# First norm's scale and shift computed in four feature quarters on VectorE, with weight chunks between them

### What is the reference?

```python
c_act = jax.nn.silu(c)
mod = c_act @ ada_w[i] + ada_b[i]                  # 1024 -> 6 * 1024
shift_t, scale_t, gate_t, shift_c, scale_c, gate_c = [m[:, None, :] for m in jnp.split(mod, 6, axis=-1)]
h = rmsnorm(x, norm_g[i, 0]) * (1.0 + scale_t) + shift_t
...
q, k, v, r, a_lr = jnp.split(h @ w_in, [hk, 2 * hk, 2 * hk + D_MODEL, 2 * hk + 2 * D_MODEL], axis=-1)
log_a = jax.nn.log_sigmoid((a_lr @ w_a2 + b_a).astype(f32)) / GLA_TAU
```

### What was edited?

Shift and scale are made in four quarters of 256 features, both by VectorE, in steps of 2 x 256 columns; their rows are loaded by quarter and by half of the depth. After each quarter TensorE sums over partitions, VectorE finishes shift and scale, ScalarE writes that quarter of h, and TensorE multiplies a value chunk and a slice of the queries (all 512 query columns, two of the eight row blocks). ScalarE copies three quarters of the transposed x out of PSUM ahead. The keys are accumulated in banks 6 and 7 instead of 4 and 5. The rotary angles and their sine are made later, after the first scores. Chunk numbers change, since the two query chunks are loaded as four half chunks.

```diff
+            def early_load(n):
+                rows = slice((n % 2) * 512, (n % 2 + 1) * 512)
+                features = slice((n // 2) * 256, (n // 2 + 1) * 256)
+                for i, part in enumerate((SC_T, SH_T)):
+                    src = ada_d[part * D:(part + 1) * D, features][rows]
+                    sp.dma_start(early[n][:, i, :, :], src.rearrange("(k p) f -> p k f", p=P)).then_inc(early_in[n], 16)
...
+            for j in range(4):
+                if j:
+                    early_load(2 * j)
+                early_load(2 * j + 1)
...   # then value chunk gv(j), then the query slice gq(j), 512 columns of both stored chunks
```

ScalarE:

```diff
+            def norm_quarter(b):
+                act.wait_ge(quarter_mod, b + 1)
...
+                for j in range(2):
+                    kt = 2 * b + j
+                    last = act.activation(h32[:, kt, :], h32[:, kt, :] if b else ps[:, 4, j * T:(j + 1) * T],
+                                          ACT.Identity, bias=mod[:, SH_T * KT + kt:SH_T * KT + kt + 1],
+                                          scale=gsc[:, kt:kt + 1])
+                if b:
+                    ac.inc(last)
+                    act.wait_ge(act_chain, ac.n)
+                    last = act.activation(h_hi[:, 2 * b:2 * b + 2, :], h32[:, 2 * b:2 * b + 2, :], ACT.Copy)
+                last.then_inc(hh_done, 1)
...
+            for j in range(1, 4):
+                norm_quarter(j)
+                hi(gv(j))
+                hi_half(gq(j))
```

VectorE:

```diff
+            def quarter_steps(j, half):
+                if half == 0 and j >= 2:
+                    dve.wait_ge(quarter_mm, j - 1)
+                dve.wait_ge(early_in[2 * j + half], 32)
+                sums = acc[:, (j % 2) * 512:(j % 2 + 1) * 512].rearrange("p (i f) -> p i f", i=2)
+                for k in range(4 * half, 4 * half + 4):
+                    tile = early[2 * j + half][:, :, k % 4, :]
+                    if k == 0:
+                        last = dve.tensor_scalar(sums, tile, csil[:, 0:1], None, ALU.mult)
+                    else:
+                        last = dve.scalar_tensor_tensor(sums, tile, csil[:, k:k + 1], sums, ALU.mult, ALU.add)
+                    if k < KT - 1:
+                        link(last)
+                if half:
+                    last.then_inc(quarter_sum, 1)
+
+            def finish_quarter(j):
+                dve.wait_ge(quarter_mm, j + 1)
...   # three operations on 2 columns: shift, scale + 1 + bias, times the norm's weight
-            angles()
-            reduce_angle(2, 0.25)
...
-            for k in range(4, KT - 1):
-                early_step(k)
-            last_early_step()
...
+            for j in range(1, 4):
+                quarter_steps(j, 0)
+                lo_half(gq(j - 1))
+                quarter_steps(j, 1)
+                finish_quarter(j)
+                split_quarter(j)
+                lo(gv(j))
```

TensorE:

```diff
-            for k in range(KT):
-                pe.wait_ge(scale_in[k], 16)
-                for j in range(2):
-                    last = pe.matmul(ps[0:1, 2 + j, :], csil[:, k:k + 1], scale_place[k][:, j * 512:(j + 1) * 512],
-                                     start=k == 0, stop=k == KT - 1)
...
+            def sum_quarter(j):
+                pe.wait_ge(quarter_sum, j + 1)
+                for n in range(4):
+                    first = (j % 2) * 512 + n * P
+                    last = pe.matmul(ps[:, 7, 4 * j + n:4 * j + n + 1], acc[:, first:first + P], shp[:, S_ONE:S_ONE + 1],
+                                     start=True, stop=True)
+                last.then_inc(quarter_mm, 1)
...
+            first_norm()
+            pe.wait_ge(xt_done, 3)
+            sum_quarter(0)
+            pe.wait_ge(hl_done, 1)
+            first_chunk()
+            pe.wait_ge(wal_done, 1)
+            decay_part(0)
+            for j in range(1, 4):
+                query_part(j - 1)
+                sum_quarter(j)
+                pe.wait_ge(hl_done, j + 1)
+                decay_part(j)
+                h_rows(gv(j), j, 4)
+            query_part(3)
+            pe.wait_ge(a_done, 1)
```

More of the change, by code:

```diff
@@ L67 @@
 GROUPS = FT // 2
-C_GV, C_GQ, C_GK, C_GR, C_GO = 0, 4, 6, 8, 12
-C_M0 = 16
+C_GK, C_GR, C_GO = 8, 10, 14
+C_M0 = 18
+HALVES = 2
 C_DQ = C_M0 + 2 * UNITS
@@ L78 @@
 C_F1 = C_SQ + 16
-NCHUNK = C_F1 + 3 * GROUPS
+NLOAD = C_F1 + 3 * GROUPS
+NCHUNK = NLOAD - HALVES
 SH_T, SC_T, SH_C, SC_C, GA_T, GA_C = range(6)
@@ L87 @@
 ADA_RING = 4
+ADA_FIRST = 2 * KT
 COL_C = 0
@@ L267, in build @@
         used = [sem(f"used{i}") for i in range(NSLOT)]
-        shift_in = [sem(f"shift_in{k}") for k in range(KT)]
-        scale_in = [sem(f"scale_in{k}") for k in range(KT)]
+        early_in = [sem(f"early_in{n}") for n in range(8)]
         first_in = sem("first_in")
         first_hi = sem("first_hi")
+        first_lo = sem("first_lo")
+        quarter_sum = sem("quarter_sum")
+        quarter_mm = sem("quarter_mm")
+        quarter_mod = sem("quarter_mod")
+        xt_done = sem("xt_done")
         ada_more = [sem(f"ada_more{i}") for i in range(ADA_RING)]
-        ada_half = sem("ada_half")
         ada_step = sem("ada_step")
-        ada_pe = sem("ada_pe")
-        srow_done = sem("srow_done")
         ada_mm = sem("ada_mm")
@@ L393, in build, with gv, gq @@
         block = ctx.enter_context(nc.Block())
+        def gv(j):
+            return 2 * j
+        def gq(j):
+            return 2 * j + 1
         (TR_N0, TR_GO, TR_N1, TR_N2, TR_DO, TR_N3, TR_N4, TR_RA, TR_RB, TR_N5, TR_N6, TR_N7) = range(12)
@@ L463, in ffn_chunk @@
             return c0 + (part if g == 0 else 3 * g - 1 + part - (g == GROUPS - 1))
-        STORED = list(range(NCHUNK))
+        STORED = [c // 2 for c in range(C_GK)] + [c - HALVES for c in range(C_GK, NLOAD)]
         for c0 in (C_M0, C_M1):
             for u in range(UNITS):
-                STORED[mlp_up(c0, u)] = c0 + max(2 * u - 1, 0)
-                STORED[mlp_down(c0, u)] = c0 + min(2 * u + 2, 2 * UNITS - 1)
+                STORED[mlp_up(c0, u)] = c0 - HALVES + max(2 * u - 1, 0)
+                STORED[mlp_down(c0, u)] = c0 - HALVES + min(2 * u + 2, 2 * UNITS - 1)
         for c0 in (C_F0, C_F1):
@@ L472, in build @@
                 for part in range(2):
-                    STORED[ffn_chunk(c0, g, part)] = c0 + (part if g == 0 else 3 * g - 1 + part)
-                STORED[ffn_chunk(c0, g, 2)] = c0 + min(3 * g + 4, 3 * GROUPS - 1)
-        assert sorted(STORED) == list(range(NCHUNK))
+                    STORED[ffn_chunk(c0, g, part)] = c0 - HALVES + (part if g == 0 else 3 * g - 1 + part)
+                STORED[ffn_chunk(c0, g, 2)] = c0 - HALVES + min(3 * g + 4, 3 * GROUPS - 1)
+        assert sorted(STORED[C_GK:]) == list(range(C_GK - HALVES, NCHUNK))
         def tile_1(h):
@@ L519, in _ @@
             sp.dma_start(cols[:, 0:COL_CONV], cols_d[:, 0:COL_CONV]).then_inc(cols_in, 16)
-            scale_load(0)
-            shift_load(0)
-            scale_load(1)
             sp.dma_start(x[:, :, :], x_d).then_inc(x_in, 16)
+            early_load(0)
             sp.dma_start(shp[:, 0:S_LATER], shp_d[:, 0:S_LATER]).then_inc(shp_in, 16)
[L525 to L535, removed]
+            for j in range(4):
+                if j:
+                    early_load(2 * j)
+                early_load(2 * j + 1)
+                s, first = gv(j) % NSLOT, j * P
+                if j == 0:
+                    sp.dma_start(raw[:, s, 0:D], stream_d[first:first + P, 0:D]).then_inc(first_in, 16)
+                    sp.dma_start(raw[:, s, D:2 * D], stream_d[first:first + P, D:2 * D]).then_inc(raw_in[s], 16)
+                else:
+                    if j >= 2:
+                        sp.wait_ge(lo_done[s], 1)
+                    sp.dma_start(raw[:, s, :], stream_d[first:first + P, :]).then_inc(raw_in[s], 16)
+                s = gq(j) % NSLOT
+                if j >= 2:
+                    sp.wait_ge(lo_done[s], 1)
+                src = stream_d[4 * P:6 * P, 512 * j:512 * (j + 1)].rearrange("(n p) c -> p n c", p=P)
+                sp.dma_start(raw[:, s, 0:D].rearrange("p (n c) -> p n c", n=2), src).then_inc(raw_in[s], 16)
@@ L536, in _ @@
             sp.dma_start(shp[:, S_LATER:NSHP], shp_d[:, S_LATER:NSHP]).then_inc(shp_rest, 16)
             sp.dma_start(cols[:, COL_CONV:NCOL], cols_d[:, COL_CONV:NCOL]).then_inc(cols_rest, 16)
-            for c in range(NSLOT, NCHUNK):
+            for c in range(C_GK, NLOAD):
                 s, v = slot_visit(c)
@@ L652, in hi @@
             def hi(c):
-                if not isinstance(c, tuple) and c >= NCHUNK:
+                if not isinstance(c, tuple) and c >= NLOAD:
                     return
@@ L721, in boundary, with hi_half @@
                         evacuate(first, 3, multiplied(c0 + 1), func)
-            def norm_rows(stage, scale_col, bias_col):
-                for b in range(4):
-                    act.wait_ge(tr_done, 4 * stage + b + 1)
-                    for j in range(2):
[L727 to L735, removed]
```

(204 more changed lines are left out.)

94 lines of the change are left out of this document (40 added, 54 removed).

### What did one profiled run look like?

How to read it: one execution, slowest core, us unless ns; L and a number is a source line. 1 busy time by engine, 2 the same in 40 slices (tenths; PEclk the granted TensorE clock), 3 DMA queues, 4 the chain that set the end, 5 groups by cost and what they waited for, 6 DMA issues and landing times.

```text
span 1364.3 us, 18715 instructions
## 1 busy us (share of the span) xinstructions
PE 1327.8 (97%) x7720; PEld 1138.5 (83%) x7720; DVE 985.0 (72%) x1149; ACT 691.1 (51%) x908; POOL 81.6 (6%) x146
## 2 busy tenths in 40 slices
PE   6999999999999999999999999999999999999996
PEld 2797898988877899998898778988898977888885
DVE  4998887886897877556874445788886445788885
ACT  3733554444657654444534444565555455666552
POOL 0212111110112000000000000000000000000000
PEclk9999999999999999999999999999999999999998
DMA  9896498885681576554465434455554632355530
GB/s 375 352 350 222 159 348 296 295 315 203 252 319 41 200 258 247 197 188 168 167 214 190 155 126 153 155 211 188 188 195 153 217 112 93 124 195 206 191 148 31
DMA packets 46693, 279.66 MB, mean 205 GB/s; under 512 B 5328, under 2 KB 5712, under 8 KB 19600
## 3 DMA queue, kind: packets, MB, share of 16 engines
q1 hardware_dynamic: 33696, 231.57, 46.6%
q0 software_dynamic: 12912, 46.90, 9.2%
HBM read 277.40 MB, written 1.05 MB: 204 GB/s over the span
## 4 chain that ended last, share of the span: by engine, by line
PE 78%; DVE 14%; issue 3%; ACT 2%; DMA 2%; SPq 1%; POOL 0%; DVEq 0%; POOLq 0%; ACTq 0%
PE ps L1834 28%; PE ps L2015 10%; PE ps L1894 6%; PE ps L1997 6%; PE ps L1998 5%; PE ps L1999 5%; PE ps L1933 5%; PE ps L2013 4%; DVE acc L1106 3%; DVE w_lo L1096 3%; DMA early_a<-in_ada_w 1%; ACT w_hi L660 1%; PE ps L1916 1%; PE ps L2018 1%; DVE acc L1121 1%
## 5 line engine op out<-in xcount | busy, mean ns | idle before, releaser
L1096 DVE TENSOR_TENSOR w_lo<-raw,w_hi 128x2048 fp32r<-128x2048 f32 x209 | 475.9, 2289 | 148.5 <-ACT w_hi L660 147.7
L660 ACT ACTIVATE w_hi<-raw 128x2048 fp32r<-128x2048 f32 x209 | 397.5, 1909 | 145.9 <-PE ps L1834 94.8
L1997 PE MATMUL ps<-h_both,w_hi 128*128 128x256 f32 x768 | 218.8, 285 | 0.5 <-DVE g_q L1353 0.5
L1998 PE MATMUL ps<-h_both,w_hi 128*128 128x256 f32 x768 | 217.4, 283 | 0.0
L1999 PE MATMUL ps<-h_both,w_lo 128*128 128x256 f32 x768 | 217.3, 283 | 0.0
L2015 PE MATMUL ps<-h_both,w_hi 128*128 128x512 f32 x576 | 200.3, 396 | 0.3 <-issue 0.3
L1834 PE MATMUL ps<-w_hi,h_both 128*128 128x512 f32 x592 | 169.1, 392 | 0.0
L1997 PEld LDWEIGHTS ps<-h_both,w_hi 128*128 128x128 f32 x768 | 146.4, 191 | 2.1 <-DVE g_q L1353 0.6
L1998 PEld LDWEIGHTS ps<-h_both,w_hi 128*128 128x128 f32 x768 | 146.5, 191 | 1.5 <-issue 0.5
L1999 PEld LDWEIGHTS ps<-h_both,w_lo 128*128 128x128 f32 x768 | 146.5, 191 | 0.0
L2013 PE MATMUL ps<-h_both,w_lo 128*128 128x256 f32 x504 | 140.6, 279 | 0.0
(11 more groups left out here) (327 smaller groups left out, 1919.7 us busy)
## 6 DMA issues: line engine op xcount, KB each, us to landing
raw<-in_stream SPq DMA_DIRECT2D x209, 1024.0 KB, 4.9
ada<-in_ada_w POOLq DMA_DIRECT2D x80, 512.0 KB, 6.2
ada<-in_ada_w SPq DMA_DIRECT2D x4, 512.0 KB, 5.7
early_hi<-in_ada_w SPq DMA_DIRECT2D x4, 512.0 KB, 12.9
early_lo<-in_ada_w SPq DMA_DIRECT2D x4, 512.0 KB, 12.9
row<-in_gate_b POOLq DMA_DIRECT2D x4, 512.0 KB, 5.5
x<-in_x SPq DMA_DIRECT2D x1, 1024.0 KB, 9.0
early_a<-in_ada_w SPq DMA_DIRECT2D x2, 512.0 KB, 15.7
```

Of the source, the lines that this page charges most:

```text
L660: act.activation(w_hi[:, s, :], raw[:, s, :], ACT.Copy).then_inc(hi_done[s], 1)
L1096: dve.tensor_tensor(w_lo[:, s, :], raw[:, s, :], w_hi[:, s, :].bitcast(f32), ALU.subtract)\
L1997: pe.matmul(out, wh, h_hi[:, kt, :], start=kt == 0, stop=False)
L1998: pe.matmul(out, wh, h_lo[:, kt, :], start=False, stop=False)
```

### What were the times without the change?

| what | value |
|---|---|
| time, median of three | 1367.96 us |
| the profiled execution: time, span | 1366.08 us, 1364.3 us |
| PE, DVE, ACT busy | 1327.8, 985.0, 691.1 us |
| mean granted clock of PE | 0.992 |
| first matmul of the weight stream (line 1834) | at 39.99 us |
| share of PE in the chain that ended last | 78% |

### Faster or slower?

New time over old: 1.0287, so slower.

The changed kernel takes 1408.11 us (median of four, 1407.32 to 1408.27); the kernel before took 1369.43 us (median of four, 1367.72 to 1371.84: the three runs given above and one more). The ratio is 1.0287, 95% interval 1.0268 to 1.0306: 39 us more, where 13 were forecast. The profiled execution has a span of 1406.3 us against 1364.3 us.

A forecast was written before the change was run, and what follows sets the result against it. The prediction took VectorE's in-order work in the first 120 us as the bound: 18 to 19 us late, about 5 given back, so 1368 + 14 = 1382 us. It predicted 1381 us, range 1366 to 1393.

The forecast's parts named there:

- VectorE, not TensorE, would decide, and would come late: First 120 us: VectorE arrives 18 to 19 us late at the first mixer's scores and states; TensorE gains perhaps 20 us.
- VectorE's steps grow from about 11 to about 24 us: Shift and scale on VectorE: 32 steps of 512 columns replace eight of 1024, about 24 us against 11, 13 more.
- A round trip stands VectorE idle 3.7 us a quarter: Each quarter, VectorE waits for half the sum and ScalarE operations: 3.7 us, about 15 in all, about 4 more idle.
- About 5 us come back later: After the first mixer's scores and states, later gaps on VectorE and TensorE's head start give back about 5 us.
- The other side, 1358 us if the round trips overlap: If round trips and DMA waits overlap and VectorE keeps up, near 1358 us; faster by over 0.3% was given 0.12.

### Why was the prediction right about the direction and wrong about the size?

The main cause: the four quarters do not overlap. TensorE's program puts a value chunk and a query slice ahead of the sum that releases the next quarter. The value chunk needs its low half (a chunk of weights less its rounded half), which VectorE makes only after the quarter before. So each quarter goes once round VectorE, TensorE, VectorE, ScalarE and back, a ring of waits of 17.3 us a turn. VectorE reaches the gate of the decay at 91.3 us instead of 47.7, with 26 us more idle and 17.5 us more busy time. Moving the sum ahead of the query slice took the kernel from 1408.1 to 1397.2 us, moving the gate matmuls ahead of the last value chunk took it to 1399.1 us, both together to 1391.3 us, with all work left in. Two places in one engine's program order thus make 14 to 17 of the 39 us lost, more than half of the 26 us by which the forecast fell short. The 22 to 25 us that are left with both moves are explained only in part. With the value chunks also cut to a third of their matmuls the kernel took 1394.0 us, no less, and with VectorE's steps shortened besides it took 1387.9 us. Where the other 20 us lie no run shows.

- *VectorE, not TensorE, would decide, and would come late; TensorE's earlier start would not help.* Right as to the lateness: the first value chunk started at 24.4 us instead of 40.0, and the kernel was 2.9% slower. What held VectorE back, though, was in large part TensorE's order.
- *VectorE's steps grow from about 11 to about 24 us, and these 13 us lie on the path.* The size was right: four times 0.48, 2.33 and 3.11 us is 23.7 us. The place was wrong. In the three turns the steps end about 4 us before the sum is there, and cutting them by 1.9 us a quarter left the time at 1408.5 us. Only in the first quarter the first four steps lay in the chain of waits, ahead of the norm of x. With both moves made and the value chunks cut to a third the same cut was worth 6.1 us (1394.0 to 1387.9 us), up to 1.9 of them from faster sums, so the steps count in what remains once the ring is opened.
- *A round trip stands VectorE idle 3.7 us a quarter, 15 in all, 4 more than before.* This is the step that failed. The sum was taken as starting when the steps end, and as 1.8 us long. It was shorter, 0.95 us, but TensorE was still busy with the query slice when the steps ended, and ScalarE's high half came after its norm as well. Measured: 15.9 us waiting for the sums, 6.3 for ScalarE's parts of h and the first chunk, 3.3 for the high halves, together 25.5 us. Against the 10.8 us of idle time before, that is about 15 us more, not 4.
- *Missing altogether:* the gate of the decay. Its matmuls moved behind the last value chunk and query slice, and VectorE stood still for 9.9 us before it. The order of TensorE's instructions in the diff showed this.
- *About 5 us come back later.* 1.6 us did: 43.6 us late at the gate, 42.0 us at the end. TensorE's lead was of no use, as it waits for products that VectorE makes in order. From 106 to 121 us it did not run at all, until VectorE had finished the next part of the adaptation; in the kernel before it did not wait there.
- *The other side, 1358 us if the round trips overlap.* They did not overlap. Even with both moves the kernel stayed 1.8% above the kernel before. Of the 24.9 us of lateness at the gate that remained, 17.4 us are VectorE's own busy time and 7.5 us idle time. About 7 of the 17.4 us are low halves that the kernel before makes only after this point, yet the kernel with both moves was still 24.0 us late at the end.

The Trainium skill, "PSUM — Partial Sum Buffer", section "Engine vs sequencer instructions", says that the queues of ScalarE, VectorE and GpSimd are strict FIFO and that matmuls start and complete in program order. The trace agrees: the sum with its operands ready at 50.2 us starts at 53.2 us, right behind the last matmul of the query slice.

Not tried: making the high half of a value chunk on ScalarE before the norm of its quarter. ScalarE was idle 12.4 to 12.8 us before that norm, and the high half (1.9 us) and the low half behind it (2.3 us) lie in the ring.

### What carries over to other kernels?

When a stage is cut into pieces so that engines can overlap, write out one turn in each engine's program order and look for the instruction that releases the next piece: whatever stands ahead of it in its queue is part of every turn, however short it is itself. Put the releasing operation (here a sum of 0.95 us) first and the bulk work behind it. A round trip is to be costed from what the other engine is doing at that moment, not from the length of the operation waited for. Shortening the work of an engine that already waits only lengthens its wait: with VectorE's steps cut by 1.9 us a quarter the wait grew from 3.95 to 7.19 us (1.9 us of it by the cut, the rest by a slower value chunk), and the kernel was no faster.

### What did the hardware show that was not expected?

- Less work for TensorE made its own short work slower: with the value chunks cut to a third of their matmuls it stood idle 4.9 us, and the sum behind took 1.87 us instead of 0.95, at a granted clock of 0.50, the lower of its two levels. The second value chunk, with the same matmuls, took 7.15 us in the changed kernel, 8.28 us with the gate matmuls moved ahead and 8.52 us with VectorE's steps cut by 1.9 us a quarter; why the clock differs there is open. In the turns of the changed kernel the granted clock was 0.79 to 0.80 of full, and a value chunk took 7.1 us against 5.53 us at full clock in the kernel before. The Trainium skill, "TensorE: Matmul & The Clock Gate", section "What's actually happening", says that "the default state is throttled, and activity releases the throttle"; these rows agree.
- With the adaptation rows loaded as pieces of 256 floats (1 KB) and the query weights as pieces of 512 floats, the saturated DMA moved 369 to 372 GB/s from 10 to 40 us, against 409 to 411 GB/s with adaptation rows of 1024 floats before. That the size of the pieces is the cause was not tested. VectorE's first step waited for such a load until 10.2 us; after that no wait of VectorE up to the gate of the decay was ended by a DMA.
